# Weighting the experts' outputs at their eviction and adding them to the residual rows by accumulating gathers

## What was changed

The pair's weight is brought to the rows of the slots: `named` gets a second half with the weights in it, the 18 matmuls make 50 columns in place of 25, and the new 25 are copied to `share`, one weight per row of each slot. The evictions of a slot's result multiply by it. The table `ys` then has weighted rows, and the combination is only a sum. GpSimd reads the number of half slots used, waits until the slots with rows are stored, and issues 18 gathers with `compute_op=ALU.add` straight into `x1`: nine for the first choices, then nine for the second, each of these behind the landing of the first gather of its tile. SyncE stores `y` from `x1` when both have landed. VectorE's last loop and its buffers go. As the gathers may start before the last slots are stored, the part of `ys` that may stay unused (slots 17 to 24, 1,024 rows, 4 MB) is filled once from the input `x`, by a DMA that SyncE issues at the start of the stage, behind the two copies; ScalarE waits for it ahead of slot 0, and for `share` (`TOK_DONE`) in place of the end of the matmuls.

```diff
-YB = 4
+SURE = (2 * N_TOK // HALF) // 2
...
-        named = wo[:, 3, 0:HOT * SLOTS].rearrange("p (c s) -> p c s", s=SLOTS)
+        named = wo[:, 3, 0:HOT * 2 * SLOTS].rearrange("p (c s) -> p c s", s=2 * SLOTS)
...
+                later = slice(SURE * P, SLOTS * P)
+                sp.dma_start(t["ys"][later, :], t["x"][0:(SLOTS - SURE) * P, :]).then_inc(ys_set, 16)
...
-                    T, s = P if n < PT else N_DEC, n % 2
-                    waits(sp, seen, (y_dve.sem, y_dve.at(n, 2)))
-                    sp.dma_start(t["y"][n * P:n * P + T, :], yt[s][0:T, :]).then_inc(yt_out[s].sem, 16)
+                    T = P if n < PT else N_DEC
+                    sp.wait_ge(y_in[n], 32)
+                    sp.dma_start(t["y"][n * P:n * P + T, :], x1[0:T, n, :]).then_inc(y_out, 16)
+                sp.wait_ge(y_out, 16 * TILES)
...
-                    last = pe.matmul(hTp[:, 0:SLOTS], hot[0:T, c, :], named[0:T, c, :], start=c == 0, stop=c == HOT - 1)
+                    last = pe.matmul(hTp[:, 0:2 * SLOTS], hot[0:T, c, :], named[0:T, c, :], start=c == 0, stop=c == HOT - 1)
...
-                    act.activation(yo[s][:, 0:512], acc[:, 0:512], ACT.Copy).then_inc(a_out.sem, 1)
+                    act.activation(yo[s][:, 0:512], acc[:, 0:512], ACT.Copy,
+                                   scale=share[:, at(j)]).then_inc(a_out.sem, 1)
...
-                act.wait_ge(rt_dve, SX_DONE)
-                act.wait_ge(rt_pe, 2)
+                act.wait_ge(rt_dve, TOK_DONE)
+                act.wait_ge(ys_set, 16)
...
-                w13_in.wait(pool, NE)
+                used = pool.value_load(sxi[0:1, 2 * SLOTS + NE - 1:2 * SLOTS + NE], min_val=NE, max_val=2 * SLOTS)
+                for s in range(2):
+                    waits(pool, settled, (ys_out[s].sem, ys_out[s].at((used + (3 - 2 * s)) // 4)))
+                for k in range(2):
+                    for n in range(TILES):
+                        T = P if n < PT else N_DEC
+                        if k:
+                            pool.wait_ge(y_in[n], 16)
+                        pool.indirect_dma_start(x1[0:T, n, :], None, t["ys"][:, :],
+                                                bass.IndirectOffsetOnAxis(pos[0:T, k * N + n:k * N + n + 1], 0),
+                                                compute_op=ALU.add).then_inc(y_in[n], 16)
                 for s in range(2):
                     ys_out[s].wait(pool, NS + 1 - s)
-                for n in range(TILES):
-                    T, s = P if n < PT else N_DEC, n % YB
-                    if n >= YB:
-                        y_dve.after(pool, n - YB, "b")
-                    for k in range(2):
-                        pool.indirect_dma_start(gy[s][k][0:T, :], None, t["ys"][:, :],
...
-                step(dve.tensor_tensor(named, reach[:, :, 0:SLOTS], reach[:, :, 1:SLOTS + 1], ALU.subtract))
-                step(dve.tensor_tensor(named, named, tid[:, :].unsqueeze(2).to_broadcast([P, HOT, SLOTS]), ALU.mult))
+                step(dve.tensor_tensor(named[:, :, 0:SLOTS], reach[:, :, 0:SLOTS], reach[:, :, 1:SLOTS + 1], ALU.subtract))
+                step(dve.tensor_tensor(named[:, :, SLOTS:2 * SLOTS], named[:, :, 0:SLOTS],
+                                       wt[:, :, :].rearrange("p k n -> p (k n)").unsqueeze(2).to_broadcast(BN), ALU.mult))
+                step(dve.tensor_tensor(named[:, :, 0:SLOTS], named[:, :, 0:SLOTS],
+                                       tid[:, :].unsqueeze(2).to_broadcast(BN), ALU.mult))
...
+                step(dve.tensor_copy(share[:, :], hTp[:, SLOTS:2 * SLOTS]))
...
-                    dve.tensor_copy(yo[s][:, 512:1024], acc[:, 512:1024]).then_inc(d_out.sem, 1)
+                    dve.tensor_scalar(yo[s][:, 512:1024], acc[:, 512:1024], share[:, at(j)], None, ALU.mult
+                                      ).then_inc(d_out.sem, 1)
...
-                for n in range(TILES):
...
-                    y_dve.did(dve.scalar_tensor_tensor(out=out, in0=gy[s][0][tr, :], scalar=wt[tr, 0, n:n + 1],
-                                                       in1=x1[tr, n, :], op0=ALU.mult, op1=ALU.add), "a")
...
-                    y_dve.did(dve.scalar_tensor_tensor(out=out, in0=gy[s][1][tr, :], scalar=wt[tr, 1, n:n + 1],
-                                                       in1=out, op0=ALU.mult, op1=ALU.add), "b")
```

More of the change, by code:

```diff
@@ L2250, in mix_and_experts @@
         sxi = sb("sxi", [P, 2 * SLOTS + NE], I32)
-        tok = sb("tok", [P, SLOTS], U32)
+        tok, share = sb("tok", [P, SLOTS], U32), sb("share", [P, SLOTS])
         hot = wo[:, 0:3, :].rearrange("p k n -> p (k n)")[:, 0:HOT * P].rearrange("p (c r) -> p c r", r=P)
-        named = wo[:, 3, 0:HOT * SLOTS].rearrange("p (c s) -> p c s", s=SLOTS)
+        named = wo[:, 3, 0:HOT * 2 * SLOTS].rearrange("p (c s) -> p c s", s=2 * SLOTS)
         reach = wo[:, 4, 0:HOT * (SLOTS + 1)].rearrange("p (c s) -> p c s", s=SLOTS + 1)
@@ L2267, in mix_and_experts @@
         yo = [cat, x]
-        gy = [[w13[:, 4 * s + 2 * k:4 * s + 2 * k + 2, :].rearrange("p a b -> p (a b)") for k in range(2)]
-              for s in range(YB)]
-        yt = yo
         const_in, cat_in, x_in = mix.const_in, mix.cat_in, mix.x_in
@@ L2296, in mix_and_experts @@
         e_pool = Steps(sem("e_pool"), "ix.0 ix.1")
-        y_dve = Steps(sem("y_dve"), "a b")
-        gy_in = [Count(sem(f"gy_in{s}"), 32) for s in range(YB)]
-        yt_out = [Count(sem(f"yt_out{s}"), 16) for s in range(2)]
+        y_in = [sem(f"y_in{n}") for n in range(TILES)]
+        y_out, ys_set = sem("y_out"), sem("ys_set")
         NS = SLOTS // 2
@@ L2306, in _ @@
             def _(sp):
-                for c in (cat_in, x_in, h2_out, w13_in, w2_in, *yt_out):
+                for c in (cat_in, x_in, h2_out, w13_in, w2_in):
                     c.open(sp)
@@ L2571, in hidden_transposed, with output @@
                                    ACT.Copy).then_inc(a_hT.sem, 1)
-                def output(j, s, fill):
+                def output(j, s, fill, at=lambda j: bass.ds(j, 1)):
                     ps_out.wait(act, j, 1)
                     ys_out[s].wait(act, fill)
-                    act.activation(yo[s][:, 0:512], acc[:, 0:512], ACT.Copy).then_inc(a_out.sem, 1)
+                    act.activation(yo[s][:, 0:512], acc[:, 0:512], ACT.Copy,
+                                   scale=share[:, at(j)]).then_inc(a_out.sem, 1)
                     waits(act, seen, (a_out.sem, a_out.at(j, 1)), (d_out.sem, d_out.at(j, 1)))
@@ L2662, in _ @@
                     xg_in[s].wait(pool, NS - s)
-                w13_in.wait(pool, NE)
+                used = pool.value_load(sxi[0:1, 2 * SLOTS + NE - 1:2 * SLOTS + NE], min_val=NE, max_val=2 * SLOTS)
[9 more added lines that the diff above has]
+                                                compute_op=ALU.add).then_inc(y_in[n], 16)
                 for s in range(2):
                     ys_out[s].wait(pool, NS + 1 - s)
-                for n in range(TILES):
-                    T, s = P if n < PT else N_DEC, n % YB
-                    if n >= YB:
-                        y_dve.after(pool, n - YB, "b")
-                    for k in range(2):
-                        pool.indirect_dma_start(gy[s][k][0:T, :], None, t["ys"][:, :],
-                                                bass.IndirectOffsetOnAxis(pos[0:T, k * N + n:k * N + n + 1], 0)
-                                                ).then_inc(gy_in[s].sem, 16)
             @block.vector
             def _(dve):
-                for c in (dve_g, dve_c, dve_s, dve_r, hidden, d_xT, d_out, y_dve):
+                for c in (dve_g, dve_c, dve_s, dve_r, hidden, d_xT, d_out):
                     c.open(dve)
@@ L2829, in _ @@
                                               op0=ALU.mult, op1=ALU.add))
-                step(dve.tensor_tensor(named, reach[:, :, 0:SLOTS], reach[:, :, 1:SLOTS + 1], ALU.subtract))
-                step(dve.tensor_tensor(named, named, tid[:, :].unsqueeze(2).to_broadcast([P, HOT, SLOTS]), ALU.mult))
+                BN = [P, HOT, SLOTS]
+                step(dve.tensor_tensor(named[:, :, 0:SLOTS], reach[:, :, 0:SLOTS], reach[:, :, 1:SLOTS + 1], ALU.subtract))
[3 more added lines that the diff above has]
+                                       tid[:, :].unsqueeze(2).to_broadcast(BN), ALU.mult))
                 for c in range(0, HOT, 3):
@@ L2896, in _ @@
                 output(SLOTS - 1, 0, NS)
-                for n in range(TILES):
[L2899 to L2902, removed]
-                    y_dve.did(dve.scalar_tensor_tensor(out=out, in0=gy[s][0][tr, :], scalar=wt[tr, 0, n:n + 1],
-                                                       in1=x1[tr, n, :], op0=ALU.mult, op1=ALU.add), "a")
-                    y_dve.after(dve, n, "a")
-                    y_dve.did(dve.scalar_tensor_tensor(out=out, in0=gy[s][1][tr, :], scalar=wt[tr, 1, n:n + 1],
-                                                       in1=out, op0=ALU.mult, op1=ALU.add), "b")
 G4_DONE = 6
@@ L2915 @@
 A_DONE = PD_DONE + 5
```

(4 more changed lines are left out.)

2 lines of the change are left out of this document (removed).

## The computation

```python
xp = xp + yp.astype(xp.dtype)                                  # residual after the mixer ("x1" in the kernel)
xp = xp + hier_moe(rms_norm(xp, ffn_norm[l]), *moe_params)     # the same for the sample rows

def hier_moe(h, wg, bg, we, be, w1, w3, w2):
    ...
    g_w = jnp.take_along_axis(g_prob, g_idx[:, None], axis=1)  # one of 4 groups
    top_v, top_i = lax.top_k(e_logit, TOPK_INNER)              # two of its 4 experts
    w = g_w * jax.nn.softmax(top_v, axis=-1)
    hid = jax.nn.silu(einsum('td,edf->tef', t, w1)) * einsum('td,edf->tef', t, w3)
    hid = hid * comb[..., None]                                # comb: w at the two experts, 0 elsewhere
    return einsum('tef,efd->td', hid, w2)
```

## Baseline

| what | us |
|---|---|
| median of 3 runs | 1809.95 (1809.82 to 1818.72) |
| the profiled execution | 1809.21 |
| its span | 1807.4 |
| around the span | 1.8 |

### One profiled run, no edit

How to read it: one execution, slowest core, us unless ns; L and a number is a source line. 1 busy time by engine, 2 the same in 40 slices (tenths; PEclk the granted TensorE clock), 3 DMA queues, 4 the chain that set the end, 5 groups by cost and what they waited for, 6 DMA issues and landing times. The chain is left out here.

```text
span 1807.4 us, 30589 instructions
## 1 busy us (share of the span) xinstructions
PE 1582.9 (88%) x10840; PEld 919.2 (51%) x10841; DVE 871.1 (48%) x2355; ACT 575.3 (32%) x1157; POOL 167.5 (9%) x223
## 2 busy tenths in 40 slices
PE   6999999999996879998998888979998598899980
PEld 3555555555555556776555655644554333333320
DVE  1545556555654324444576655553333444334435
ACT  1122212221121222332676655541111044344430
POOL 0111011110110001111000000000000011001104
PEclk9999999999996989999699999999999699999995
DMA  9201011001045655551554544132326268887217
GB/s 310 100 27 38 30 42 39 20 30 37 30 165 197 223 152 138 132 172 53 170 193 156 159 141 136 38 105 87 109 88 224 78 220 288 282 289 234 81 59 296
DMA packets 134817, 242.44 MB, mean 134 GB/s; under 512 B 22442, under 2 KB 104538, under 8 KB 134170
## 3 DMA queue, kind: packets, MB, share of 16 engines
q1 hardware_dynamic: 122826, 176.33, 30.7%
q0 software_dynamic: 8176, 51.39, 8.4%
q10 hardware_dynamic: 3696, 13.13, 1.8%
HBM read 199.63 MB, written 70.53 MB: 149 GB/s over the span
## 5 line engine op out<-in xcount | busy, mean ns | idle before, releaser
L410 PE MATMUL p_acc<-sa_room,p_hT 128*128 128x384 f32 (+2 forms) x1152 | 423.4, 522 | 12.8 <-DMA b_s<-in_state_b 5.8
L410 PEld LDWEIGHTS p_acc<-sa_room,p_hT 128*128 128x128 f32 x1152 | 217.3, 192 | 193.1 <-issue 103.3
L2458 PE MATMUL m_hid<-m_w,m_xT 128*64 x400 | 180.3, 604 | 18.4 <-ACT m_xT L2560 17.1
L2460 PE MATMUL m_hid<-m_wo,m_xT 128*64 128x512 f32 x400 | 180.3, 605 | 0.0
L2391 PE MATMUL m_acc<-m_wo,m_catT 128*128 128x512 f32 (+1 forms) x288 | 135.1, 625 | 9.6 <-DVE m_st L2712 5.8
L1267 ACT ACTIVATE pa_p<-pa_p,pa_nb 128x64 f32<-128x64 f32 (+8 forms) x192 | 123.5, 644 | 37.8 <-DVE pa_nb L1302 36.5
L2458 PEld LDWEIGHTS m_hid<-m_w,m_xT 128*64 128x64 f32 x400 | 55.0, 139 | 135.5 <-issue 135.5
L1183 PE MATMUL pa_tp<-pa_ident,pa_p 128*128 128x128 f32 (+1 forms) x660 | 105.6, 290 | 10.5 <-ACT pa_pT L1256 6.9
L1256 ACT ACTIVATE pa_pT<-pa_tp 128x512 f32<-128x512 f32 (+2 forms) x144 | 74.4, 537 | 83.5 <-PE pa_tp L1183 83.1
L2479 PE MATMUL m_acc<-m_w,m_hT 128*64 x200 | 92.7, 607 | 5.7 <-ACT m_hT L2570 5.2
L1183 PEld LDWEIGHTS pa_tp<-pa_ident,pa_p 128*128 128x128 f32 (+1 forms) x660 | 69.8, 141 | 49.5 <-issue 20.1
(11 more groups left out here) (381 smaller groups left out, 2396.5 us busy)
## 6 DMA issues: line engine op xcount, KB each, us to landing
m_w<-in_moe_w SPq DMA_DIRECT2D x48, 1024.0 KB
sa_room<-in_cache_a SPq DMA_DIRECT2D x16, 1536.0 KB
out_a_s<-in_cache_a POOLq DMA_DIRECT2D x8, 3048.0 KB
sc_x<-in_cache_c SPq DMA_DIRECT2D x64, 256.0 KB, 4.0
tmp_ys<-m_cat ACTq DMA_DIRECT2D x13, 512.0 KB, 6.3
sa_room<-in_w_in SPq DMA_DIRECT2D x3, 2048.0 KB, 17.3
sa_room<-in_w_in SPq DMA_DIRECT2D x4, 1536.0 KB, 13.7
tmp_ys<-m_x ACTq DMA_DIRECT2D x12, 512.0 KB, 6.3
```

What stands on the lines that cost most here:

```text
L410: last = pe.matmul(bank(i, c)[:, 0:cw], hT[i % 2][:, k, :], w[c][:, k, :], start=k == 0, stop=k == KD - 1)
L2458: pe.matmul(hid[s][0:HALF, :], xT[:, k, 0:HALF], w13[:, bass.ds(e % WB * KD + k, 1), :].rearrange("p o n -> p (o n)"), start=first, stop=last)
L2460: done = pe.matmul(hid[s][HALF:P, :], xT[:, k, HALF:P], low13[:, k, :], start=first, stop=last)
```

## Measured

Change in run time: -1.4%.

The changed kernel's median is 1786.34 us over 4 runs (1784.47 to 1792.11), beside 1810.16 for the kernel before on the same chip: a ratio of 0.9861, with a 95% interval of 0.9829 to 0.9893. The forecast was 1786.3 in a range of 1766 to 1806, and faster by over 0.5% at 0.74. The profiled execution of the changed kernel is the longest of its four, 1792.11 us with a span of 1790.3.

What follows compares the result with a forecast made beforehand. The tail was bound by waiting for the last slot while DMA engines stood empty. Gathers starting at 1718.5, plus 3.0 and 58.8 us of double-byte traffic, then 4.2 to the span's end and 1.8, gave 1786.3 us; range 1766 to 1806.

Steps and rivals of the forecast that it cites:

- Twice the bytes: DMA engines at the end: each adding gather costs its bytes twice, 2.56 us, against 1.28 for bytes once.
- the formula 1742.9 + 21.7 m: Forecast time in us if each adding gather costs m times its bytes on the DMA engines; m = 2 taken.
- D: GpSimd's DMA queue: adding gathers run one after another, 1840 us at 6.4 us each; slower from 5.2 each; chance 0.13.
- A: Combination: the add is nearly free (m up to 1.15), slot 24 ends last, 1767 us; chance 0.25.
- C: Combination: no measurable change, within 0.5% (9 us); m near 3 gives 1808 us; chance 0.11.
- E: Adding gathers: no early start, count of used slots 25, start at 1764, end 1832 us; chance 0.02.
- B: The forecast itself: m from 1.15 to 2.64, likeliest m = 2, 1767 to 1800 us; chance 0.49.
- The start: GpSimd's first adding gather at 1718.5, set by the landing of slot 24's input gather, not by slot 19.
- The routing: Ahead of the slots: one more multiply, wider matmuls (0.8 us) and the copy to `share`, together 1.7 us later.
- The fill: Stage's start, SyncE's queue: filling slots 17 to 24 is hidden with 0.5 us to spare, 0 taken, upper end 12.
- The evictions: Slot results multiplied by weights on ScalarE and VectorE: 0 to 0.15 us, only in the last slot; 0 taken.
- the forecast's second sign of being wrong: Evictions of the last five slots waiting for `ys` stores that the gathers hold up; one has 11 us to spare.

Runs made afterwards that it cites:

- that with half: Against the changed kernel, the first nine gathers overwrite `x1` and only the second choices' nine add: 1775.19 us, 0.9807 of the kernel before.
- late start: Against the changed kernel, GpSimd waits for all 25 slots before the adding gathers: 1832.59 us, 1.0128 of the kernel before.
- the mixed kernel: Against the changed kernel, input-gather wait moved behind the adding gathers, second nine gathers plain and added by VectorE: 1778.20 and 1774.09 us.
- the early start: Against the changed kernel, GpSimd's wait for the last two input gathers moved behind the adding gathers: 1780.03 us, 0.9837 of the kernel before.

## Afterwards

### Why the prediction was right, and where only by its sum

**Twice the bytes: right as a ratio, low in its unit.** An adding gather was put at twice a plain one and costs 1.92 times it. The kernel without the add goes back to 1.02, that with half to 1.45, that with a late start has 1.93: the price belongs to the operand. But the formula 1742.9 + 21.7 m counts bytes at 410 GB/s, 1.28 us for a tile. By that count the plain gather's 1.44 us is an m of 1.12 and the adding one's 2.76 us an m of 2.16, which would put the end 3.5 us later than forecast. From the first gather to the end of the span it took only up to 1.9 us more than the forecast's 66.0. The share reads 1.04 to 1.06 there, so some 5% of the engine time counted is more than the time that passed; that makes up for most of it. The reason given, that an add has two rows to bring in for each one that it writes, fits the price; no trace shows the reads apart. The Trainium skill's "Collectives: The Full Stack", in the section on the bandwidth ceiling and the fold count, has a ratio of 1.93 between a collective that copies and one that adds, and gives the two source reads as the reason, not the add's own cycles. The 1.92 measured here, on another kind of transfer, agrees with it.

**The rivals.** D needed 4.2 us or more a gather, each behind the one before. From the first gather's issue to that of the last store of `y`, which waits for the last landing, it is 63.3 us, 3.5 for each gather, though even the quickest took 6.3 us to land. So adding gathers do overlap, and the engines' share of 1.04 to 1.06 leaves no gaps between them. A falls with the price, C too, and E with the first gather's place. (The prediction gives B's range twice, 1767 to 1800 by its formula and 1775 to 1797 without a working; the result lies in both.)

**The start: right in its cause, and the run moved it.** 1718.5 was forecast; three traces have 1722.45, 1713.66 and 1718.23, as slot 24's input gather goes with the run (1715.60, 1706.77, 1711.52). After that gather it is 6.7 to 6.9 us, forecast 6.1. That this gather and not slot 19 sets it is shown by the start moved ahead of its landing.

**The routing: right in sign, mis-sized.** From the logits' end to the first input gather it was 26.96 us and is 28.18: 1.2 more, not 1.7. The term that failed is the matmuls' 0.8: 50 columns for 25 took 8.42 us against 8.25, 0.17 more, near the lower end. The slope from 160 columns does not hold down there. The weight loads fill the same stretch (8.26 us, 8.12 before), so they, and not the columns, seem to set the pace; no run tried it.

**The fill: mis-sized.** Nothing was forecast, with 0.5 us to spare; the last load of tile 1 landed at 1237.77 instead of 1235, and tile 1 is 0.6 to 1.9 us late. The spare was too thin to say zero. The term that was low is the copy's time: the fill landed 17.5 us after its issue, where 2 to start and 12.4 at 338 GB/s make 14.4. The row with that rate has a copy on GpSimd's queue, the fill is on SyncE's, with tile 1's loads; what of this slows it isn't shown.

**The evictions: right.** VectorE's takes 751 ns for 691, ScalarE's 0.69 us for 0.60, within the bounds, and nothing shows it at the end.

**GpSimd: cost missed, without effect.** The gathers were put at 0.94 to 1.38 us; an adding one takes 1.54 in the median, and the 18 some 34 us with 0.30 between. By the late start's trace it still ends 30 us before the span.

**Rival A's floor: 5 us too low.** 1767 was worked out, and the kernel without the add takes 1772. Its last store of `ys` was issued at 1762.38, 3.0 us after that of before (1.7 forecast), and the span ended 7.4 us later, for which 4.1 was taken (2.6 to land, 1.5 to close). The store landed after 2.6 us, at 1765.0, as taken. The step that failed is the closing: 1.5 us was read off an end set by the stores of `y`, for which SyncE waits. For the last store of `ys` GpSimd waits, and behind its wait stands its drain, 3.57 us here and in the traces with half of the adds and of the mixed kernel; then come some 1.0 us in which the engines meet. Why the drain takes so long isn't shown, nor was another engine given that wait.

**The evictions of the last slots**, the forecast's second sign of being wrong, did not wait for stores: the slowest one, slot 22's, landed 12.5 us after its issue, at 1758.05, and its buffer is needed at 1766.10, where TensorE ends the wait.

**The sum** held because the terms that were off are small: 0.5 us less for the routing, 0.6 to 0.8 more to the start, up to 1.9 more for the engines, and of the fill mostly nothing by the end of the mixing part. A part of the closeness is luck: the input gather that sets the start came anywhere from 1706.8 to 1715.6 in the three traces, and the medians of three series go from 1786.2 to 1788.5.

### What to carry to other kernels

A combination that ends on full DMA engines gains from an earlier start, not from doing the sum in the transfer: the add takes a compute engine's work away but here nearly doubles the DMA engines' time. Where VectorE has room, let a part of the gathers be plain and add on VectorE (nine of 18 were tried, not more). Look at what stands ahead of the first transfer on its queue: one wait, moved behind, was worth 5 us. And look at which engine waits for the very last transfer, since its own closing comes behind that: 3.6 us on GpSimd.

### What was not expected

**Instructions behind a register read wait longer beside adding gathers.** ScalarE reads an expert's number into a register ahead of each copy of low weights (L2590). Between the issue of slot 22's store of `ys` and that copy ScalarE has only this read and a wait for weights that were loaded long ago. First the kernel before, then the changed one, then the one without the add, then the one with the late start:

```profile
1739.48 0.36 ACTq L2579 DMA_DIRECT2D tmp_ys<-m_cat  x1
1740.66 1.91 ACT L2592 ACTIVATE m_wo<-m_w 128x2048 f32 x1 [3.25 <-issue]
```

```profile
1745.59 0.36 ACTq L2577 DMA_DIRECT2D tmp_ys<-m_cat  x1
1747.89 1.91 ACT L2590 ACTIVATE m_wo<-m_w 128x2048 f32 x1 [5.21 <-issue]
```

```profile
1741.76 0.36 ACTq L2577 DMA_DIRECT2D tmp_ys<-m_cat  x1
1743.06 1.91 ACT L2590 ACTIVATE m_wo<-m_w 128x2048 f32 x1 [3.01 <-issue]
```

```profile
1746.97 0.36 ACTq L2577 DMA_DIRECT2D tmp_ys<-m_cat  x1
1748.16 1.91 ACT L2590 ACTIVATE m_wo<-m_w 128x2048 f32 x1 [2.69 <-issue]
```

From the end of the issue to the copy it is 0.82, 1.94, 0.94 and 0.83 us; the two other traces of the changed kernel have 1.95 and 2.08, that with the early start 1.34. So the time goes with adding gathers that are under way, and not with full engines alone: some 1.1 us here. The last slot's result is evicted 28.0 us after its transposes in the changed kernel, against 25.7 before and 26.1 without the add. It costs the changed kernel nothing, since the gathers end later still. Whether it is the read that is slower, and why, wasn't tried.

**A full share says nothing of the rate.** The same share of 1.03 to 1.06 moved 204 to 293 GB/s with adding gathers and 421 with plain ones. A store of a slot, which had landed after 6.3 us in the median and 8.5 at most, took up to 12.5 beside them.
